# A two-layer hybrid encoder step on eight cores: two counts of a top-k search moved ahead of the attention, the takeover moved to its seventh step, and one chunk's low part shared by two engines

## The chip, the cores and the metric

The kernel runs as one program on all eight NeuronCores of one Trainium2 chip. Each core works on its own tiles of the sequence and exchanges nothing with the others. The metric is the device time of the slowest core, in microseconds (us), and the median over runs counts.

## What is computed

The reference is one step of a streaming encoder of two layers on 1024 prompt frames and 64 sample frames, all in float32. Cut to what matters here:

```
# layer 0, branch A: sparse attention, the keys are picked by an indexer
rel   = relu(einsum('btnd,bsd->btns', iq, ik))
score = where(admissible, einsum('btns,btn->bts', rel, iw), -inf)
sel_score, sel = lax.top_k(score, min(256, L // 4))
p     = softmax(q @ k[sel].T / 8);  out_a = p @ v[sel]
# layer 0, branch B: each frame attends to its own and the 8 previous chunks of 64, plus a bias by distance
# layer 1: sliding window of 128 with sinks
h = h + concat(out_a, out_b) @ w_out
h = h + (silu(rmsnorm(h) @ w1_gate) * (rmsnorm(h) @ w1_up)) @ w2      # after every layer
```

## The kernel before

Each core owns a tile of 128 query rows (tile 0, "own", slot 7 of 8 key slots) and computes the tile before it as well (tile 1, "halo", slot 6), since the second layer needs it.

**Split products.** Weights and activations are each split into a high part in the matmul's reduced float32 and a low part that holds the rest, and a product is three matmuls (high by high, low by high, high by low; lines 671 to 673). Weights come in chunks of at most 128 x 2048 through a ring of four buffers. For a chunk, SyncE loads `raw`, ScalarE copies it to `w_hi` (`split_hi`, line 401), and the low part `w_lo = raw - w_hi` (`lo_part`, line 406) is made by GpSimd alone or, for the chunks that `shared` names, by GpSimd and VectorE in parts (`pool_share`, `split_lo_rest`). TensorE waits in `wait_split` for both parts. Chunks 2 and 3 are the two halves (k = 0 to 3 and 4 to 7) of the indexer's query projection.

**Projection of layer 0.** `project` runs over 26 units, numbered u: units 0 to 7 are "ikv" (indexer key, key, value) for the eight slots, 8 and 9 are "iq" for the own and the halo tile, 10 to 15 "bk", 16 to 21 "bv", 22 and 23 "bq", 24 and 25 "aq". After unit u TensorE turns (transposes) the result of unit u-2. VectorE sums squares (`sums`, line 1402), scales and rotates a unit (`finish`, lines 1445 to 1472), and merges cached keys (`blend`, line 1486). GpSimd makes the reciprocal square roots (`rstd`, lines 1210 and 1213), the rotation tables (`tables`, line 1193) and, in `biased` (lines 1259 and 1260), the sum of mask and bias for branch B. ScalarE squares (`squares`, line 950), moves the turned blocks out of PSUM (`turned_out`, line 974) and scales the bias once (line 1040), after unit 23.

**The search.** The top-k of a row is found as a threshold: 16 rounds on the upper half of a score's bits, 16 on the lower, each a count over the row of scores that reach the bound, a comparison with the rank, and a new bound. Then come six final operations (above, left, equal, scan, choose, mask; lines 1382 to 1392) that turn the threshold into a mask of 0 or -1e30 written over the scores. The halo tile's search is VectorE's alone. The own tile's search is begun on ScalarE (`own_items`: line 991 a count, 994 and 996 the small steps, 1007 the distance that leaves bf16 in the upper half) and finished on VectorE: item `merge` of tile 0 (line 1378) joins the halves and waits for ScalarE's distance, ScalarE's lower counts wait for that merge, and item `take_over` (line 1380) takes the bound over from ScalarE when all of ScalarE's 26 items are done. In both versions ScalarE does 16 upper and 8 lower counts, VectorE the last 8 bits and the final operations.

**Who runs the search when.** Three tables of numbers set it. `ITEMS_AFTER` gives VectorE's items after each unit, `OWN_AFTER` ScalarE's. In the attention VectorE does `ITEMS_PER_STEP` = 5 in each step and ScalarE `OWN_PER_STEP` = 1 in each of the first seven steps and the rest in the eighth.

**Attention of layer 0.** Sixteen steps n, each of two heads: 0 to 3 branch B on the own tile, 4 to 7 branch B on the halo tile, 8 to 11 branch A on the halo tile, 12 to 15 branch A on the own tile. In a step TensorE makes the logits (line 746, `s_banks`), times values for step n-2 (line 791) and transposes the probabilities of step n-1 (line 774). VectorE's `mask_logits` (line 1631) adds bias or mask, scales, and finds the maximum, one instruction a head, and its search items follow in the same queue. ScalarE does the exponentials (line 1066) and moves the transposed probabilities out (line 1082). The logits of step n+1 overwrite the bank that `mask_logits(n)` reads. Before step 8 the halo search has to be complete, before step 12 the own search: whatever is left of it runs there in one piece,

```
for j, done in ((2, HALO_ITEMS), (3, len(SEARCH))):
    if layer == 0 and n == plan.first[j]:
        topk_items(max(0, done - items[0]))
```

In steps 8 to 11 ScalarE and GpSimd also split the four chunks of the output projection, which follows the attention. After it come the feed-forward part and the whole of layer 1, where TensorE is busy most of the time.

## Time and profile before

| | |
|---|---|
| median of the runs | 793.39 us |
| profiled execution, its own time | 793.01 us |
| its span, first to last instruction, slowest core (core 3) | 791.2 us |
| spans of the eight cores | 783.7 to 791.2 us |
| TensorE busy | 702.5 us (89%) |
| VectorE busy | 513.9 us (65%) |
| GpSimd busy | 494.5 us (62%) |
| ScalarE busy | 414.6 us (52%) |
| mean granted TensorE clock, core 3 | 0.950 |

Times in the rows below are microseconds from the span's start on core 3. A row of the timeline gives start, duration, engine, line, operation, tiles and shapes, the count xN that was merged into it, and in brackets how long the engine was idle just before it and which instruction ended that. PE is TensorE, DVE is VectorE, ACT is ScalarE, POOL is GpSimd. The granted clock is 1.00 at 2.4 GHz and 0.50 at 1.2 GHz.

### The profile page before, as it was taken

What the parts mean: (1) busy time and instruction counts of PE and PEld (TensorE: products, weight loads), DVE (VectorE), ACT (ScalarE), POOL (GpSimd) and SP (SyncE); (2) the same over time, 40 slices, a digit from 0 to 9 for tenths busy, and PEclk for the clock granted to TensorE, in tenths of its full rate; (3) what the DMA queues carried; (4) which work ended last, traced back from release to release, by engine and by line L of the source; (5) the groups of instructions that cost most, each with busy time, mean ns of one, the idle gap of its engine ahead of it and who ended that gap; (6) DMA issues with size and microseconds to landing.
All of it is one profiled execution on the core that took longest, in us unless ns stands there. A gap on an engine that the chain in (4) does not pass through costs nothing.

```text
span 791.2 us, 12117 instructions; the slowest of 8 cores (783.7 to 791.2 us)
## 1 busy us (share of the span) xinstructions
PE 702.5 (89%) x4402; PEld 595.7 (75%) x4402; DVE 513.9 (65%) x1032; ACT 414.6 (52%) x688; POOL 494.5 (62%) x508
## 2 busy tenths in 40 slices
PE   1996999999779689899999999997674969999998
PEld 1995745888556457688888888885553869999998
DVE  3674478999896951857656654554745377999642
ACT  5632355775699754544444434442477345565442
POOL 3478621617863800568888878878424168999884
PEclk9998999999899989989999999999977679999999
DMA  8933900009001200635545435574021145776582
GB/s 229 279 134 112 296 35 0 28 2 324 1 1 58 103 2 1 212 141 202 210 164 193 146 120 190 166 248 173 0 107 55 54 142 196 256 263 214 195 243 73
DMA packets 21627, 110.09 MB, mean 139 GB/s; under 512 B 2880, under 2 KB 5184, under 8 KB 12480
## 3 DMA queue, kind: packets, MB, share of 16 engines
q1 hardware_dynamic: 19552, 107.68, 40.6%
q10 hardware_dynamic: 2016, 1.64, 0.6%
q8 instruction: 35, 0.57, 0.3%
q14 instruction: 24, 0.20, 0.1%
HBM read 107.02 MB, written 2.29 MB: 138 GB/s over the span
## 4 chain that ended last, share of the span: by engine, by line
PE 71%; ACT 8%; DVE 7%; issue 3%; POOL 2%; DVEq 0%; POOLq 0%; ACTq 0%
PE bank L822 13%; PE s_banks L822 13%; PE bank L823 6%; PE s_banks L823 6%; PE s_banks L671 4%; PE s_banks L673 4%; PE s_banks L672 4%; PE s_banks L746 3%; PE bank L791 3%; ACT w_hi L401 3%; PE bank L774 2%; PE bank L650 2%; PE s_banks L821 2%; ACT PT L1082 1%; POOL w_lo L406 1%
## 5 line engine op out<-in xcount | busy, mean ns | idle before, releaser
L406 POOL TENSOR_TENSOR w_lo<-raw,w_hi 128x320 fp32r<-128x320 f32 (+5 forms) x328 | 347.4, 1087 | 155.3 <-ACT w_hi L401 154.2
L401 ACT ACTIVATE w_hi<-raw 128x2048 fp32r<-128x2048 f32 (+3 forms) x102 | 175.4, 1719 | 157.3 <-PE s_banks L821 66.3
L406 DVE TENSOR_TENSOR w_lo<-raw,w_hi 128x768 fp32r<-128x768 f32 (+5 forms) x92 | 113.0, 1228 | 56.9 <-ACT w_hi L401 56.9
L822 PE MATMUL s_banks<-xg_hl,w_hi 128*128 128x512 f32 (+1 forms) x420 | 135.9, 380 | 10.8 <-DVE x L1666 10.8
L823 PE MATMUL s_banks<-xg_hl,w_lo 128*128 128x256 f32 (+1 forms) x420 | 110.7, 263 | 0.0
L822 PE MATMUL bank<-h_hl,w_hi 128*128 128x512 f32 (+1 forms) x336 | 103.7, 372 | 0.0
L822 PEld LDWEIGHTS s_banks<-xg_hl,w_hi 128*128 128x128 f32 x420 | 81.6, 194 | 19.8 <-issue 11.3
L671 PE MATMUL s_banks<-w_hi,act_hi 128*128 128x512 f32 (+1 forms) x192 | 76.7, 400 | 21.6 <-POOL w_lo L406 21.1
L823 PE MATMUL bank<-h_hl,w_lo 128*128 128x256 f32 (+1 forms) x336 | 87.0, 259 | 0.0
L823 PEld LDWEIGHTS s_banks<-xg_hl,w_lo 128*128 128x128 f32 x420 | 82.2, 196 | 1.3
L673 PE MATMUL s_banks<-w_lo,act_hi 128*128 128x512 f32 (+1 forms) x192 | 73.1, 381 | 0.0
L672 PE MATMUL s_banks<-w_hi,act_lo 128*128 128x512 f32 (+1 forms) x192 | 73.0, 380 | 0.0
L822 PEld LDWEIGHTS bank<-h_hl,w_hi 128*128 128x128 f32 x336 | 63.2, 188 | 7.4
L671 PEld LDWEIGHTS s_banks<-w_hi,act_hi 128*128 128x128 f32 x192 | 39.0, 203 | 37.0 <-issue 27.2
L823 PEld LDWEIGHTS bank<-h_hl,w_lo 128*128 128x128 f32 x336 | 63.9, 190 | 0.4
L822 PE MATMUL bank<-xg_hl,w_hi 128*128 128x512 f32 (+1 forms) x196 | 61.7, 372 | 0.0
L823 PE MATMUL bank<-xg_hl,w_lo 128*128 128x256 f32 (+1 forms) x196 | 50.8, 259 | 0.0
L1365 DVE TENSOR_SCALAR_CACHE_REDUCE flags<-score,ranking 128x896 bf16<-128x896 int16 (+2 forms) x40 | 46.9, 1172 | 1.3
L1210 POOL TENSOR_SCALAR head_rstd<-head_ss,tok_eps 128x8 f32<-128x8 f32 (+2 forms) x24 | 8.1, 337 | 63.1 <-DVE head_ss L1402 62.5
L1300 POOL TENSOR_TENSOR h_hl<-f_h,h_hl 128x256 fp32r<-128x256 f32 (+1 forms) x44 | 45.9, 1044 | 0.0
L1082 ACT ACTIVATE PT<-bank 128x512 f32<-128x512 f32 (+1 forms) x72 | 33.9, 541 | 17.9 <-PE bank L774 17.8
L673 PEld LDWEIGHTS s_banks<-w_lo,act_hi 128*128 128x128 f32 x192 | 38.6, 201 | 5.5
(207 smaller groups left out, 1474.3 us busy)
## 6 DMA issues: line engine op xcount, KB each, us to landing
raw<-in_w SPq DMA_DIRECT2D x66, 1024.0 KB, 5.5
raw<-in_w SPq DMA_DIRECT2D x32, 704.0 KB, 4.1
x_stage<-in_x_slots SPq DMA_DIRECT2D x8, 512.0 KB, 8.3
raw<-in_w SPq DMA_DIRECT2D x2, 656.0 KB, 10.4
consts<-in_consts SPq DMA_DIRECT2D x1, 1033.5 KB, 14.5
bias<-in_bias SPq DMA_DIRECT2D x1, 1028.0 KB, 7.5
score<-in_a_mask SPq DMA_DIRECT2D x1, 1024.0 KB, 5.1
kT_b<-in_cache_b_kT SPq DMA_DIRECT2D x1, 1024.0 KB, 10.6
```

What stands on the lines that cost most here:

```text
L401: act.activation(w_hi[i % RING][:, 0:w], raw[i % RING][:, 0:w], ACT.Copy).then_inc(hi_made, 1)
L406: return eng.tensor_tensor(w_lo[i % RING][:, c0:c1], raw[i % RING][:, c0:c1], w_hi[i % RING][:, c0:c1].bitcast(F32), ALU.subtract)
L671: pe.matmul(out, x_hi(k), hi, start=(k == 0), stop=False)
L672: pe.matmul(out, x_lo(k), hi, start=False, stop=False)
L673: mm = pe.matmul(out, x_hi(k), lo, start=False, stop=(k == KT - 1))
L746: mm = pe.matmul(dst[:, c:c + w], query(job, pair, r), keys(job, pair, r, c // P, w), start=True, stop=True)
L791: mm = pe.matmul(bank(6)[64 * half:64 * half + 64, P * place_:P * place_ + q], values(job, pair, half, b), PT[:, c:c + q], start=(b == 0), ...
L822: pe.matmul(out[:, 0:2 * n], hi, x_hl[:, :, 0:n], start=first, stop=False)
L823: return pe.matmul(out[:, 0:n], lo, x_hl[:, 0, 0:n], start=False, stop=False)
L1082: act.activation(dst, src, ACT.Copy).then_inc(s.pt_out, 1)
L1300: pool.tensor_tensor(h_hl[:, u, 1, 0:n], f_h[:, u % 2, 0:n], h_hl[:, u, 0, 0:n].bitcast(F32), ALU.subtract).then_inc(h_lo_made, 1)
L1365: ins = dve.tensor_scalar(flags, src, b_, None, ALU.is_ge, ALU.add, accum_out=at_least[:, ts])
```

## The change

It has three parts. Chunk 3 becomes one of the shared chunks: GpSimd makes its first half after unit 6, VectorE its second half, in `project` after `sums(6)` and ahead of `blend(4)`; GpSimd's second piece after unit 7 is gone. ScalarE does one more count after each of units 18 and 20, two fewer items after unit 22 and two after unit 23, so that its first two lower counts stand ahead of the attention and its last is done in step 5; the own tile's merge moves up by one VectorE slot (three items). VectorE starts with `take_over` in step 6, gives the search 5 items in steps 6 and 7 and 6 in steps 8 to 10, and has the last three final operations in step 11, so that nothing is left before step 12.

```
-SEARCH += bits_of(1, False, range(15, 8, -1)) + [("merge", 0, None)] + bits_of(1, False, range(8, -1, -1)) + finals_of(1)
+SEARCH += bits_of(1, False, range(15, 9, -1)) + [("merge", 0, None)] + bits_of(1, False, range(9, -1, -1)) + finals_of(1)
-ITEMS_PER_STEP = 5
+ITEMS_AT_STEP = [5] * 8 + [6] * 4
-OWN_AFTER = {13: 1, 14: 1, 15: 1, **{u: 2 for u in range(16, 22)}, 22: 3}
-OWN_PER_STEP = 1
+OWN_AFTER = {13: 1, 14: 1, 15: 1, **{u: 2 for u in range(16, 22)}, 18: 3, 20: 3, 22: 1, 23: 2}
+OWN_LAST_STEP = 5

         def shared(i):
-            return i < 2 or 4 <= i < 8 or i >= UP[0]
+            return i < 2 or 3 <= i < 8 or i >= UP[0]
         def pool_share(i):
...
+            if i == 3:
+                return CHUNKS[i] // 2

# ScalarE, attention
-                        own_items(OWN_PER_STEP if n < plan.first[2] - 1 else len(OWN_SEARCH))
+                        own_items(1 if n < OWN_LAST_STEP else len(OWN_SEARCH))
# GpSimd, projection
-                    if layer == 0 and 4 <= u < 8:
+                    if layer == 0 and u == 6:
+                        lo_part(pool, 3, 0, pool_share(3)).then_inc(lo_made, 1)
+                    if layer == 0 and 4 <= u < 6:
# VectorE, projection
+                    if layer == 0 and u == 6:
+                        split_lo_rest(dve, 3)
                     if layer == 0 and last_unit(0, 0) <= u < last_unit(0, 0) + 4:
# VectorE, attention
-                        topk_items(min(ITEMS_PER_STEP, HALO_ITEMS - items[0]) if n < plan.first[2] else ITEMS_PER_STEP)
+                        until = HALO_ITEMS if n <= OWN_LAST_STEP else len(SEARCH)
+                        topk_items(min(ITEMS_AT_STEP[n], until - items[0]))
```

The new lines shift the line numbers after them: in the changed kernel VectorE's 1365 to 1392 read 1369 to 1396, and 1631 reads 1637.

VectorE around unit 6, before (line 1402 is `sums(6)`, line 1486 the two halves of `blend(4)`):

```order
L1334 TENSOR_SCALAR tok_eps<-tok_var 128x2
L1335 TENSOR_SCALAR tok_idx<-tok_rstd 128x2
L1336 TENSOR_SCALAR tok_cached<-tok_rstd,consts 128x2
L1402 TENSOR_REDUCE head_ss<-p_sq 128x3
L1486 SCALAR_TENSOR_TENSOR ikT<-s_banks,consts,ikT 128x128
L1486 SCALAR_TENSOR_TENSOR kT_a<-s_banks,consts,kT_a 128x128
```

The same place on VectorE in the changed kernel:

```order
L1338 TENSOR_SCALAR tok_eps<-tok_var 128x2
L1339 TENSOR_SCALAR tok_idx<-tok_rstd 128x2
L1340 TENSOR_SCALAR tok_cached<-tok_rstd,consts 128x2
L1406 TENSOR_REDUCE head_ss<-p_sq 128x3
L406 TENSOR_TENSOR w_lo_82<-raw_74,w_hi_78 128x1024
L1490 SCALAR_TENSOR_TENSOR ikT<-s_banks,consts,ikT 128x128
L1490 SCALAR_TENSOR_TENSOR kT_a<-s_banks,consts,kT_a 128x128
```

One subtraction of 1024 columns now stands ahead of the blend, in whose buffer of PSUM TensorE's next turn writes.

ScalarE after units 22 and 23, before (1007 is the distance, the `p_sq` rows are the squares of units 23 and 24, 1040 scales the bias):

```order
L1007 ACTIVATE score<-score,ranking 128x1024
L950 ACTIVATE p_sq<-s_banks 128x512
L932 DMA out_bv<-v_b 128x512
L1040 ACTIVATE bias<-bias 128x2056
L950 ACTIVATE p_sq<-bank 128x512
L974 ACTIVATE qT_b<-s_banks,ranking 128x512
```

ScalarE at the same place in the changed kernel:

```order
L1009 ACTIVATE score<-score,ranking 128x1024
L952 ACTIVATE p_sq<-s_banks 128x512
L934 DMA out_bv<-v_b 128x512
L993 ACTIVATE own_flags,ranking<-score,ranking 128x1024
L996 ACTIVATE ranking<-ranking 128x1
L998 ACTIVATE ranking<-ranking 128x1
L993 ACTIVATE own_flags,ranking<-score,ranking 128x1024
L996 ACTIVATE ranking<-ranking 128x1
L998 ACTIVATE ranking<-ranking 128x1
L1042 ACTIVATE bias<-bias 128x2056
L952 ACTIVATE p_sq<-bank 128x512
L976 ACTIVATE qT_b<-s_banks,ranking 128x512
```

Two counts now stand between the squares of unit 23 and the scaling of the bias, which the squares of unit 24 follow.

VectorE between the own tile's last count and step 12, before (1382 to 1392 are the six final operations):

```order
L1382 TENSOR_SCALAR flags,ranking<-score,ranking 128x1024
L1384 TENSOR_SCALAR ranking<-ranking,consts 128x1
L1386 TENSOR_SCALAR flags<-score,ranking 128x1024
L1388 SCALAR_TENSOR_TENSOR mask_cum<-flags 128x1024
L1390 SCALAR_TENSOR_TENSOR mask_cum<-mask_cum,ranking,score 128x1024
L1392 TENSOR_SCALAR score<-mask_cum,ranking 128x1024
L1631 ISA L,neg_max<-s_banks,score 128x1024
```

VectorE between the same operations in the changed kernel:

```order
L1386 TENSOR_SCALAR flags,ranking<-score,ranking 128x1024
L1388 TENSOR_SCALAR ranking<-ranking,consts 128x1
L1390 TENSOR_SCALAR flags<-score,ranking 128x1024
L1637 ISA L,neg_max<-s_banks,score 128x896
L1637 ISA neg_max 128x1
L1637 ISA L,neg_max<-s_banks,score 128x896
L1637 ISA neg_max 128x1
L1392 SCALAR_TENSOR_TENSOR mask_cum<-flags 128x1024
L1394 SCALAR_TENSOR_TENSOR mask_cum<-mask_cum,ranking,score 128x1024
L1396 TENSOR_SCALAR score<-mask_cum,ranking 128x1024
L1637 ISA L,neg_max<-s_banks,score 128x1024
```

The first three final operations now stand ahead of step 11's two maskings, and only scan, choose and mask between those and step 12.

## Rows read from the trace of the kernel before

**Rows 1.** Who waited for whom, TensorE, 60 to 340 us: total, times, longest
```profile
PE s_banks L746 <- DVE neg_max L1631: 15.3, 5, 9.7
PE s_banks L671 <- POOL w_lo L406: 5.2, 1, 5.2
```
**Rows 2.** Timeline of TensorE around unit 8
```profile
65.03 0.44 PE L637 MATMUL s_banks<-consts,p_out 128*64 128x128 f32 x4 [1.48 <-DVE kT_a L1486]
...
68.11 0.39 PE L673 MATMUL s_banks<-w_lo,act_hi 128*128 128x512 f32 x1
73.66 0.80 PE L671 MATMUL s_banks<-w_hi,act_hi 128*128 128x512 f32 x1 [5.17 <-POOL w_lo L406]
...
79.08 0.45 PE L637 MATMUL s_banks<-consts,p_out 128*64 128x128 f32 x4
```
**Rows 3.** Timeline of GpSimd, the two halves of chunk 3
```profile
65.74 2.42 POOL L406 TENSOR_TENSOR w_lo<-raw,w_hi 128x1024 fp32r<-128x1024 f32 x1
...
71.27 2.34 POOL L406 TENSOR_TENSOR w_lo<-raw,w_hi 128x1024 fp32r<-128x1024 f32 x1
```
**Rows 4.** Timeline of VectorE in the same stretch
```profile
68.04 0.95 DVE L406 TENSOR_TENSOR w_lo<-raw,w_hi 128x768 fp32r<-128x768 f32 x1
...
72.92 1.50 DVE L406 TENSOR_TENSOR w_lo<-raw,w_hi 128x768 fp32r<-128x768 f32 x1
```
**Rows 5.** Timeline of ScalarE, from unit 23 to step 1 of the attention
```profile
187.90 1.92 ACT L1040 ACTIVATE bias<-bias 128x2056 f32<-128x2056 f32 x1 [0.44 <-DVEq L1421]
192.25 0.60 ACT L950 ACTIVATE p_sq<-bank 128x512 f32<-128x512 f32 x1 [2.42 <-PE bank L673]
...
210.71 1.14 ACT L991 ACTIVATE own_flags<-score,ranking 128x1024 uint8<-128x1024 f32 x1
...
212.29 0.29 ACT L996 ACTIVATE ranking<-ranking 128x1 f32<-128x1 f32 x1
```
**Rows 6.** Timeline of VectorE at unit 22 and at the masking of step 1
```profile
187.47 1.14 DVE L1365 TENSOR_SCALAR_CACHE_REDUCE flags<-score,ranking 128x896 bf16<-128x896 f32 x1
...
208.21 0.82 DVE L1631 CUSTOM_DVE_ANT_0 L<-s_banks,added 128x640 f32<-128x640 f32 x1
```
**Rows 7.** Timeline of GpSimd, the last reciprocal root ahead of the attention
```profile
200.58 1.67 POOL L1213 TENSOR_TENSOR head_rstd<-head_rstd,neg_half 128x8 f32<-128x8 f32 x1
```
**Rows 8.** Timeline of VectorE, steps 5 to 12
```profile
230.90 2.02 DVE L1388 TENSOR_TENSOR_SCAN mask_cum<-flags 128x896 f32<-128x896 bf16 x1
...
234.14 1.58 DVE L1392 TENSOR_SCALAR score<-mask_cum,ranking 128x896 f32<-128x896 f32 x1
...
245.46 1.09 DVE L1631 CUSTOM_DVE_ANT_0 L<-s_banks,score 128x896 f32<-128x896 f32 x1 [5.01 <-PE bank L774]
...
263.93 1.09 DVE L1631 CUSTOM_DVE_ANT_0 L<-s_banks,score 128x896 f32<-128x896 f32 x1 [0.39 <-PE bank L774]
...
265.19 1.28 DVE L1365 TENSOR_SCALAR_CACHE_REDUCE flags<-score,ranking 128x1024 bf16<-128x1024 f32 x1
...
267.01 1.28 DVE L1365 TENSOR_SCALAR_CACHE_REDUCE flags<-score,ranking 128x1024 bf16<-128x1024 f32 x1
...
273.57 3.23 DVE L1388 TENSOR_TENSOR_SCAN mask_cum<-flags 128x1024 f32<-128x1024 bf16 x1
276.83 1.28 DVE L1390 SCALAR_TENSOR_TENSOR mask_cum<-mask_cum,ranking,score 128x1024 f32<-128x1024 f32 x1
278.15 0.75 DVE L1392 TENSOR_SCALAR score<-mask_cum,ranking 128x1024 f32<-128x1024 f32 x1
```
**Rows 9.** Timeline of GpSimd, the last splits of the output projection's chunks
```profile
264.30 10.35 POOL L406 TENSOR_TENSOR w_lo<-raw,w_hi 128x512 fp32r<-128x512 f32 x8
```
**Rows 10.** Timeline of TensorE, the logits of steps 13 and 14
```profile
280.23 4.39 PE L746 MATMUL s_banks<-kT_a,qT_a 64*128 64x512 f32 x8 [9.71 <-DVE neg_max L1631]
...
288.80 2.52 PE L746 MATMUL s_banks<-kT_a,qT_a 64*128 64x512 f32 x8
```
**Rows 11.** Busy time by stretch: us, then PE, PEld, DVE, ACT, POOL busy, clock, DMA share, GB/s
```profile
246.00:270.00 24.00, 23.16 (x194) 16.51 (x194) 21.96 (x49) 22.89 (x38) 16.87 (x14) 1.00 0.26 89
```

## The prediction

> **What bounds the kernel now.** I read the busy shares first: TensorE is busy for 89% of the span, so a change elsewhere pays only where it ends a wait of TensorE. The second view is who waited for whom, for TensorE in the stretch of layer 0 up to the output projection. Two causes stand out [rows 1]. One is a single wait of 5.2 us for GpSimd's low part; the other is 15.3 us in five waits for VectorE's masking, of which one alone is 9.7 us. Both have their cause in the stretch that the change touches. The third view, the timelines, shows them in place.
>
> The first wait lies inside unit 8 [rows 2]. Its first twelve matmuls end at 68.5, its second twelve need chunk 3, and GpSimd makes the second half of that chunk's low part only at 71.27 to 73.61, behind other work [rows 3]. TensorE starts again at 73.66 and at a longer spacing: the last twelve matmuls take from 73.66 to 79.08, the first twelve took from 65.48 to 68.5.
>
> The second wait lies at step 12. From 265.19 VectorE works off the eleven search items that were left over, up to 278.90, and only then masks step 12 [rows 8]. TensorE stood idle for 9.71 us, from 270.52 to 280.23, and its next eight logit matmuls took 4.39 us, where the same eight take 2.52 us a step later [rows 10]. What TensorE waits for at the start is VectorE, and VectorE is in turn held by nothing: it is simply given too much in one place.
>
> **Term 1, chunk 3.** GpSimd's second piece (2.34 us) goes, VectorE gains one subtraction of 1024 columns. Its price from 768 columns: 0.95 us alone and 1.50 us beside busy GpSimd [rows 4], times 1024/768, is 1.27 to 2.0 us. I take 1.3, as GpSimd does only small things there. This piece stands ahead of the blend that TensorE's turn before unit 8 waited for (1.48 us idle, ended by that blend) [rows 2], so unit 8 starts later by the whole piece. GpSimd's first half ends at 68.16 [rows 3], about a microsecond later if the two engines hinder each other; the second twelve matmuls would ask for it at 69.8. So the wait goes, and nothing else is late in unit 8. Without a wait 24 matmuls take 5.6 us from 65.48, at the spacing of the first twelve, and end at 71.1. Against 79.08 that is 8.0 earlier, less 1.3: **a gain of 6.7 us**. Bounds: 8.0, if the turn hadn't waited, and 5.0, if the piece costs 2.0 us and GpSimd's half comes a microsecond late. TensorE is fully busy in the units behind it, so I carry the gain on unchanged.
>
> Here a rule of the Trainium skill fits. In SBUF — State Buffer, section "SBUF: two separate sides", it says that VectorE and GpSimd share one pair of ports, which an instruction with two SBUF inputs holds to its end while the other engine stands. The trace agrees: 1.50 us against 0.95 us for one shape [rows 4]. By that rule term 1 would be the 5.0 us of its lower bound only if both sides lose at once.
>
> **Term 2, two counts ahead of the attention.** ScalarE's first lower count needs the own tile's merge. That merge now stands where a count stands at 187.47 [rows 6]; at 1.28 us, the price of the choose, an operation of the same kind and width [rows 8], it is done at 188.75. A count with its small steps is 1.87 us (210.71 to 212.58) [rows 5], two of them and the bias scaling of 1.92 us end at 194.4. The squares of unit 24 started at 192.25 [rows 5], so they are 2.15 us late. What follows them in a chain is VectorE's sum, GpSimd's root, the two bias sums of step 0, GpSimd's last root (to 202.25) [rows 7], VectorE's rotation of unit 25, five search items, and the masking of step 1 at 208.21 [rows 6], for which TensorE waited. Some 0.3 us of gaps in that chain absorb a little: **a loss of 1.8 us**. Bounds: 0, if the chain has slack that I don't see, and 3.8, if both counts come through in full. The two counts that leave steps 6 and 7 give nothing back, because step 8's masking waited 5.01 us for TensorE's transposes [rows 8] and not for ScalarE. The extra counts after units 18 and 20 fall into stretches where ScalarE waits for TensorE, and cost nothing.
>
> **Term 3, nothing left before step 12.** In the times of before, without terms 1 and 2:
> - Steps 6 and 7 get ten items, some 3.3 and 2.4 us on VectorE. They fit ahead of step 8's masking at 245.46, behind that 5.01 us wait. I add 0.2 us.
> - A round of count, comparison and bound is 1.82 us (265.19 to 267.01) [rows 8], so six items are 3.64. Step 8: two maskings of 1.09 and the inverse (about 2.7 us), then six items, so step 9 is masked at 252.0. Step 9: two maskings, the scaling, six items; step 10 is masked from 258.4. Step 10: one round, then above and equal at about a count's 1.3 each and a small step, together 4.75; step 11 is masked from 265.2 to 267.4, where before its second masking ended at 265.0 [rows 8]. Each masking comes later than before, by 0.5 to 2.4 us, and TensorE follows 1.7 us late: its transposes of step 11 end at 272.2 instead of 270.5.
> - Step 11: scan, choose, mask. Alone they are 2.3 (2.02 us for 896 columns, times 1024/896), 1.28 and 0.75, with gaps 4.4. But GpSimd splits chunks without a pause from 264.30 to 274.65, eight pieces of 1.3 us [rows 9], and these three are of the kind that stands still beside it: the scan took 3.23 us while GpSimd's last piece ran, and the mask took 1.58 us for 896 columns where 1024 took 0.75 alone [rows 8]. I add 0.7 us for the scan and 1.1 us each for choose and mask: 7.3 us. Step 12 is masked at 274.7, and TensorE has its logits of step 13 at 276.0 instead of 280.23.
>
> **A gain of 4.2 us.** Bounds: 6.9, if the three pay nothing to GpSimd (4.4 plus small waits), and 2.5, if every piece costs a full one and steps 9 to 11 pay as well.
>
> **Term 4, the clock.** The eight logit matmuls after the long wait took 1.9 us more than a step later [rows 10]. With an idle time of 3.8 instead of 9.7 us the clock may hold or not; no row shows an idle time of that length. I take half: **a gain of 0.9 us**, bounds 0 and 3.0 (some cores lay longer at 1.2 GHz than core 3).
>
> **The sum** against the profiled execution's own 793.01 us (span 791.2, so 1.8 lie around it; the median of the runs is 0.4 higher): 793.0 - 6.7 + 1.8 - 4.2 - 0.9 = **783.0 us**, 1.3% less. From the layer's output projection on, nothing is changed. About 2% is what a measurement of this kernel can tell from no change, so this counts as within it.
>
> **Rivals.**
> - **The final operations run free and the clock holds.** For it: GpSimd's chain may have shifted so that its gaps fall under the scan. Against it: its eight pieces follow one another without a pause [rows 9]. The time is 793.0 - 6.7 + 1.8 - 6.9 - 1.9 = 779.3, and with a term 2 of nothing and the larger clock gain 776.4, which is over 2%.
> - **The start of the attention pays more.** ScalarE's counts wait for a merge that VectorE reaches late, since VectorE runs behind TensorE in units 20 to 23; each microsecond goes down the chain of term 2, and TensorE, with little to do in steps 0 and 1, goes on at 1.2 GHz. With term 2 at 3.8 plus 1.9 (the clock's price in rows 10) and term 3 at its lower bound the time is 793.0 - 6.7 + 5.7 - 2.5 = 789.5. Against it: the merge is a queue place earlier than before.
> - **Slower: the low clock spreads over steps 8 to 11.** These four steps now have a masking that comes late, so TensorE gets a wait in each. They ran at 1.00 with TensorE busy for 23.16 of 24.00 us [rows 11]. At 1.2 GHz the logits alone go from 2.52 to 4.39 us [rows 10], a factor of 1.7; on 5.8 us of work in a step that is 4.2 us more, and over steps 8 to 11 16.8. The time would be 783.0 + 16.8 = 799.8, slower than before. It decides from the third such step on: two cost 8.4, and 10.0 is the gain. Against it: the same stretch had waits for maskings already and kept 1.00. The Trainium skill tells of a kernel in which waits that come back each round drop the array's clock each round (TensorE: Matmul & The Clock Gate, "HAM oscillation — how this bites in real kernels"); the row at 1.00 doesn't show it here.
> - **The change does nothing for the end:** both waits go and come back elsewhere, at units 10 to 16 for chunks 4 to 7. For it: GpSimd's next splits follow at once. Against it: they too start earlier, by 1.3 to 2.3 us. About 791.
>
> **How the numbers follow.** My forecast has 0.56, the free final operations 0.18, the costly start 0.17, the change without effect 0.05, the slower rival 0.04. Faster by over 2% (below 777.2) needs nearly everything of the first rival: 0.08. Slower by over 2% (above 808.9) needs more than the slower rival's price: 0.02. Within 2%: 0.90. The range takes in most of the first and the third case: 777 to 789.5.
>
> **What would show it.** The 5.17 us wait in unit 8 gone, with a subtraction of 1.3 us on VectorE ahead of the blend; the squares of unit 24 about 2 us later after unit 24's end than now, and the masking of step 1 likewise; two maskings of step 11 between the final operations; scan, choose and mask at over 6.5 us together; TensorE's idle time before the logits of step 13 at 3 to 4.5 instead of 9.71 us. I am wrong if a wait for chunks 4 or 5 appears in unit 10, if that idle time is still over 7 us, or if the granted clock of steps 8 to 11 is well under 1.00.

## The result, and the profile after

The changed kernel took 784.16 us (median of ten runs; 793.27 for the kernel before beside it): a ratio of 0.989, 95% interval 0.987 to 0.991. That is a gain of 1.1%, clear of no change, and less than 2%. All ratios here compare undisturbed runs; on some executions the cores of one die ran at a lower clock for their whole span, which lifts a few medians and is left out. The profiled execution took 789.63 us, more than the median, because of one core, number 1. The view of the cores shows it:

```profile
core 1: 787.8 us, clock 0.948
core 2: 775.2 us, clock 0.960
core 3: 780.7 us, clock 0.950
```

The time is that of the slowest of eight cores, and these now differ by up to 12.6 us. I therefore read the stages on all eight. The table is made from the TensorE timelines: each stage's length in us, the mean over eight cores, with "g n" for the start of the logits of step n.

| stage | before | after | by what |
|---|---|---|---|
| wait for the turn ahead of unit 8 | 0.91 (0 or 1.5) | 1.86 (1.1 or 2.6) | +0.94; 1.1 on like cores: VectorE's half of chunk 3 |
| unit 8 | 13.19 | 6.57 | -6.62: the wait in it is gone |
| end of unit 8 to g0 | 120.33 | 120.28 | TensorE is busy throughout |
| g0 to g2 | 9.74 | 11.34 | +1.60 |
| g2 to g8 | 31.94 | 32.43 | +0.49: no experiment separates its cause |
| g8 to g12 | 23.53 | 25.63 | +2.10 |
| g12 to g13 | 15.69 | 8.61 | -7.08: nothing left before step 12 |
| g13 to g14 | 9.74 | 10.64 | +0.90: the clock; 9.71 in a second execution of the changed kernel (below) |
| g14 to the output projection | 20.75 | 20.76 | |
| from there to the end | 481.29 | 481.04 | |

**Who waited for whom.** TensorE, 57 to 320 us, core 3: total, times, longest.

```profile
PE s_banks L748 <- DVE neg_max L1637: 8.8, 6, 2.2
PE s_banks L639 <- DVE kT_a L1490: 2.6, 1, 2.6
```

The wait for the masking was 15.3 us in five [rows 1]. It is 8.8 us in six, none over 2.2 us. The wait for GpSimd's low part has no row any more; the turn ahead of unit 8 waits longer instead.

**Unit 8.** TensorE on core 3, whose clock fell here:

```profile
61.15 0.44 PE L639 MATMUL s_banks<-consts,p_out 128*64 128x128 f32 x4 [2.62 <-DVE kT_a L1490]
61.60 0.65 PE L673 MATMUL s_banks<-w_hi,act_hi 128*128 128x512 f32 x1
...
65.33 0.40 PE L673 MATMUL s_banks<-w_hi,act_hi 128*128 128x512 f32 x1
...
68.83 0.44 PE L639 MATMUL s_banks<-consts,p_out 128*64 128x128 f32 x4
```

VectorE, same core:

```profile
59.27 1.22 DVE L406 TENSOR_TENSOR w_lo<-raw,w_hi 128x1024 fp32r<-128x1024 f32 x1
60.40 0.34 DVE L1490 SCALAR_TENSOR_TENSOR ikT<-s_banks,consts,ikT 128x128 f32<-128x128 f32 x1
```

The second twelve matmuls no longer wait [rows 2]. The new subtraction takes 1.22 us, and by 1.14 us the turn waits longer (2.62 against 1.48). The matmuls up to 65.0 take 0.63 to 0.65 us where one takes 0.40 behind them: the clock was at 1.2 GHz from 61.6 to about 65. Four cores (1, 3, 4 and 7) had the long wait and the fall, and unit 8 took 7.2 to 8.2 us there; the other four waited 1.1 us, and it took 5.66.

**The start of the attention.** ScalarE on core 3:

```profile
178.23 1.15 ACT L993 ACTIVATE own_flags<-score,ranking 128x1024 uint8<-128x1024 f32 x1 [1.09 <-DVE score L1382]
...
180.16 1.15 ACT L993 ACTIVATE own_flags<-score,ranking 128x1024 uint8<-128x1024 f32 x1
...
181.97 1.91 ACT L1042 ACTIVATE bias<-bias 128x2056 f32<-128x2056 f32 x1
183.78 0.57 ACT L952 ACTIVATE p_sq<-bank 128x512 f32<-128x512 f32 x1
```

The squares of unit 24 follow the counts and the scaling without a gap; before, ScalarE had waited 2.42 us for TensorE ahead of them [rows 5].

**The end of the search.** VectorE on core 3, steps 8 to 12:

```profile
237.56 1.09 DVE L1637 CUSTOM_DVE_ANT_0 L<-s_banks,score 128x896 f32<-128x896 f32 x1 [2.92 <-PE bank L776]
...
255.29 1.71 DVE L1390 TENSOR_SCALAR flags<-score,ranking 128x1024 bf16<-128x1024 f32 x1
...
257.94 1.08 DVE L1637 CUSTOM_DVE_ANT_0 L<-s_banks,score 128x896 f32<-128x896 f32 x1
258.95 2.57 DVE L1392 TENSOR_TENSOR_SCAN mask_cum<-flags 128x1024 f32<-128x1024 bf16 x1
261.55 2.12 DVE L1394 SCALAR_TENSOR_TENSOR mask_cum<-mask_cum,ranking,score 128x1024 f32<-128x1024 f32 x1
263.70 1.64 DVE L1396 TENSOR_SCALAR score<-mask_cum,ranking 128x1024 f32<-128x1024 f32 x1
265.38 1.23 DVE L1637 CUSTOM_DVE_ANT_0 L<-s_banks,score 128x1024 f32<-128x1024 f32 x1
```

GpSimd beside it, where before it had done the same eight pieces in 10.35 us [rows 9]:

```profile
256.40 13.93 POOL L406 TENSOR_TENSOR w_lo<-raw,w_hi 128x512 fp32r<-128x512 f32 x8
```

TensorE, the logits of steps 12, 13 and 14:

```profile
258.07 2.99 PE L748 MATMUL s_banks<-kT_a,qT_a 64*128 64x512 f32 x8 [0.85 <-DVE neg_max L1637]
...
266.67 4.92 PE L748 MATMUL s_banks<-kT_a,qT_a 64*128 64x512 f32 x8 [2.16 <-DVE neg_max L1637]
...
278.21 2.54 PE L748 MATMUL s_banks<-kT_a,qT_a 64*128 64x512 f32 x8
```

Scan, choose and mask stand alone between two maskings, 6.4 us long. TensorE's idle time is 2.16 instead of 9.71 us [rows 10], and yet its logits behind it take 4.92 us. The stretches by busy time show where the low clock lies (us, then PE, PEld, DVE, ACT, POOL busy, clock, DMA share, GB/s); core 2 first, then core 3:

```profile
267.00:279.00 12.00, 11.09 (x88) 7.37 (x90) 7.57 (x13) 7.80 (x14) 4.76 (x5) 1.00 0.01 1
```

```profile
267.00:279.00 12.00, 12.00 (x59) 8.07 (x60) 4.87 (x9) 4.77 (x10) 3.33 (x3) 0.59 0.01 1
```

In the same 12 us core 2 did 88 matmuls and core 3 did 59, busy all the time: the clock fell here on seven cores, and not on core 2. Its step 13 took 7.32 us, core 3's 11.54. The falls are seen best side by side. Granted clock in stretches of 4 us, from 224 to 280, put together from the view by stretch:

```
core   224  228  232  236  240  244  248  252  256  260  264  268  272  276
 0    1.00 1.00 1.00 1.00 1.00 1.00 1.00 1.00 1.00 1.00 1.00 0.94 0.50 0.70
 1    1.00 1.00 1.00 1.00 1.00 0.80 0.50 0.84 1.00 1.00 1.00 1.00 1.00 0.64
 2    1.00 0.76 0.81 1.00 1.00 1.00 1.00 1.00 1.00 1.00 1.00 1.00 1.00 1.00
 3    1.00 0.63 0.95 1.00 1.00 1.00 1.00 1.00 1.00 1.00 0.82 0.50 0.50 0.90
 6    1.00 1.00 1.00 1.00 0.83 0.74 1.00 1.00 1.00 1.00 1.00 0.74 0.50 0.90
```

Cores 4, 5 and 7 go as core 3. Each core has one or two falls in this stretch, and at three places: with the logits of step 7 (cores 2, 3, 4, 5 and 7), of step 9 (1 and 6) and of step 13 (all but 2). At each of them TensorE has just waited for a masking, 2.16 us ahead of step 13 and as follows ahead of steps 7 and 9 on core 3, which fell at the first and held at the second:

```profile
227.05 2.09 PE L748 MATMUL s_banks<-kT_b,qT_b 64*128 64x512 f32 x8 [1.92 <-DVE neg_max L1637]
...
238.71 2.78 PE L748 MATMUL s_banks<-kT_a,qT_a 64*128 64x512 f32 x8 [1.33 <-DVE neg_max L1637]
```

### The profile page after: what moved, and what is told of

It reads as the page before. It is cut to its first block, busy times and chain, and to the rows that moved or that the text cites. A ratio compares the mean times of both kernels' runs of the same rounds, so it can differ in the third digit from the quotient of the medians.

```text
span 787.8 us, 12119 instructions; the slowest of 8 cores (775.2 to 787.8 us)
## 1 busy us (share of the span) xinstructions
PE 708.7 (90%) x4402; PEld 599.5 (76%) x4402; DVE 517.0 (66%) x1033; ACT 415.4 (53%) x688; POOL 497.1 (63%) x507
## 3 DMA queue, kind: packets, MB, share of 16 engines
q10 hardware_dynamic: 2016, 1.64, 0.6%
HBM read 107.02 MB, written 2.29 MB: 139 GB/s over the span
## 4 chain that ended last, share of the span: by engine, by line
PE 64%; DVE 12%; ACT 9%; issue 3%; POOL 3%; DVEq 0%; POOLq 0%; ACTq 0%
PE bank L824 14%; PE s_banks L824 13%; PE bank L825 6%; PE s_banks L825 6%; PE bank L793 3%; PE s_banks L748 3%; DVE flags L1369 3%; ACT w_hi L401 3%; PE s_banks L673 3%; PE s_banks L675 2%; PE s_banks L674 2%; PE bank L652 2%; PE bank L776 2%; PE s_banks L823 2%; ACT PT L1084 2%
```

## The experiments

Each kernel ran beside the kernel before. Stage lengths are means over the eight cores of one profiled execution, unless a core is named. Where the clock falls differs from one execution of a kernel to the next, so in steps 8 to 11 and from step 13 to 14 a difference of about 1 us between two such means shows nothing.

**The two parts by themselves.** First chunk 3 in the kernel before, the search as it was:

```
-            return i < 2 or 4 <= i < 8 or i >= UP[0]
+            return i < 2 or 3 <= i < 8 or i >= UP[0]
...
+                    if layer == 0 and u == 6:
+                        split_lo_rest(dve, 3)
```

> The kernel before with the edit of chunk 3 alone. Theory: the two parts of the change are separate, and this one carries the larger share: unit 8 takes 5.7 to 8.2 us in place of 13.2, every later stage stays as it was before (9.7 from the logits of step 0 to those of step 2, 23.5 in steps 8 to 11, 15.7 from step 12 to step 13), 6.6 us less in all, ratio 0.990 to 0.993. Rival: the weights of the projection set the pace after unit 8, and the gain is given back in the 120.3 us between unit 8 and the attention, ratio 0.998 to 1.000.

Ratio 0.993 (0.991 to 0.995). Unit 8 took 6.57 us, the stretch to the attention 120.26, steps 8 to 11 23.54, step 12 to 13 15.70: as the theory had it, and the rival falls. One stage did not stay as it was: step 13 to 14 took 10.83 us instead of 9.74, behind the same wait of 9.7 us. Six cores took 11.5 us there, against three before. On core 3 the turn ahead of unit 8 waits 1.10 us for the blend, the lesser of the two lengths that it has in the changed kernel:

```profile
62.55 0.44 PE L639 MATMUL s_banks<-consts,p_out 128*64 128x128 f32 x4 [1.10 <-DVE kT_a L1490]
```

The other part is the changed kernel with the opposite edit.

> The changed kernel with chunk 3 as in the kernel before. Theory: the search alone gives 2.5 to 3.5 us (ratio 0.996): +1.6 from step 0 to step 2, +1.4 to +2.1 in steps 8 to 11, -7.1 from step 12 to step 13, +0.9 from step 13 to step 14; the turn before unit 8 waits 1.5 us or less on every core, as it did before the change. Rival: the late start of the attention comes from chunk 3, which lets the projection end 6.6 us earlier and its transfers fall elsewhere; then the stretch from step 0 to step 2 takes 9.7 here and the search alone gives 4 to 5 us (ratio 0.994).

Ratio 0.996 (0.995 to 0.998). Unit 8 took 12.98 us, steps 0 and 1 11.69 (11.34 in the changed kernel), so the late start belongs to the search and not to chunk 3, and this rival falls too. The two parts together give 0.7% and 0.4%, the whole 1.1%: they add.

**VectorE's half behind the blend.**

```
-                    if layer == 0 and u == 6:
-                        split_lo_rest(dve, 3)
...
                     blend(layer, u - 2)
+                    if layer == 0 and u == 6:
+                        split_lo_rest(dve, 3)
```

> The changed kernel with VectorE's half of chunk 3 behind the blend of unit 4. Theory: the piece in front of the blend is what makes TensorE wait 2.6 us for the turn ahead of unit 8 on four cores and lets the clock fall there: the wait goes back to 1.5 us or less, unit 8 takes 5.7 us on nearly every core (mean 5.7 to 6.2 instead of 6.6, the start of unit 8 about 1 us earlier on those four), 1 to 2 us less in all. Rival: the half that is now late by the 0.5 to 1 us of the blend becomes what unit 8 waits for, and unit 8 takes 6.5 to 8 us on every core, no gain over the changed kernel.

Ratio 0.9875 (0.986 to 0.989), not told apart from the changed kernel. Half of the theory held: the turn ahead of unit 8 waited 1.5 us or not at all, and unit 8 took the same 6.60 to 6.65 us on every core, with no fall of the clock. But a new wait of 0.65 us stood in its middle on each. TensorE and GpSimd, core 3:

```profile
67.68 0.50 PE L673 MATMUL s_banks<-w_hi,act_hi 128*128 128x512 f32 x1 [0.65 <-POOL w_lo L406]
```

```profile
65.23 2.40 POOL L406 TENSOR_TENSOR w_lo<-raw,w_hi 128x1024 fp32r<-128x1024 f32 x1
```

GpSimd's half ends at 67.63, and that, not VectorE's (over at 64.56), is what unit 8 waits for once it starts a microsecond earlier. So 1.1 us ahead of unit 8 went and 0.95 (6.61 - 5.66) came back in it, as the rival had it in kind, though with the other engine's half; only against a core whose clock had fallen is unit 8 shorter, by 0.6 to 1.6 us.

**One count behind the squares of unit 24.**

```
-OWN_AFTER = {13: 1, 14: 1, 15: 1, **{u: 2 for u in range(16, 22)}, 18: 3, 20: 3, 22: 1, 23: 2}
+OWN_AFTER = {13: 1, 14: 1, 15: 1, **{u: 2 for u in range(16, 22)}, 18: 3, 20: 3, 22: 1, 23: 1, 24: 1}
```

> The changed kernel with the second of the two counts behind the squares of unit 24 instead of ahead of them. Theory: it is ScalarE's queue (two counts of 1.9 us and the bias scaling of 1.9 us ahead of the squares of unit 24) that pushes unit 24's squares, then GpSimd's powers and additions, and so the start of the attention: steps 0 and 1 take 9.7 to 10.2 us instead of 11.3, 1.2 to 1.6 us less in all, nothing else moves. Rival: the loss is from the additions of GpSimd and the clock, whose fall at the start of the attention is there before the change too; then the stretch stays at 11.3 us within 0.3.

Steps 0 and 1 took 9.60 us on every core: the whole loss of the changed kernel, and 0.1 more. ScalarE on core 3 shows the squares ahead of the second count:

```profile
181.69 1.15 ACT L993 ACTIVATE own_flags<-score,ranking 128x1024 uint8<-128x1024 f32 x1 [1.06 <-DVE score L1382]
...
183.50 1.91 ACT L1042 ACTIVATE bias<-bias 128x2056 f32<-128x2056 f32 x1
185.47 0.60 ACT L952 ACTIVATE p_sq<-bank 128x512 f32<-128x512 f32 x1
...
186.53 1.15 ACT L993 ACTIVATE own_flags<-score,ranking 128x1024 uint8<-128x1024 f32 x1
```

The ratio was 0.9868 (0.985 to 0.988), and the mean span 2.9 us under that of the changed kernel's first profiled execution, but only 0.7 under that of its second; the stage shows the gain and the total hardly does. One thing moved that the theory kept still: on four cores the clock fell within steps 8 to 11 (27.4 to 27.6 us, 25.6 where it held) and not in step 13 (7.3 us there). The changed kernel's second execution has such a core too, so the edit need not be the cause.

**GpSimd's late splits.** In the changed kernel's program GpSimd splits the third and fourth output chunk in steps 10 and 11. I moved both to step 12.

```
+OUT_SPLITS_AT = [{8: (0,), 9: (1,), 12: (2, 3)}, {2 * k: (k,) for k in range(4)}]
...
-                    if out_chunk_at(layer, n) is not None:
-                        split_lo(pool, out_chunk_at(layer, n))
+                    for i in OUT_SPLITS_AT[layer].get(n, ()):
+                        split_lo(pool, OUT[layer] + i)
```

> The changed kernel with GpSimd's splits of the third and fourth output chunk behind step 11 (in step 12) instead of in steps 10 and 11. Theory: VectorE's scan, choosing and masking take 6.4 us because GpSimd's subtractions run beside them; without these they take 4.2 to 4.8, the copy behind them 0.4 instead of 1.2, so step 12 to step 13 takes 6.2 to 7.0 us instead of 8.6, and where the clock then does not fall, step 13 to 14 takes 7.3 instead of 10.5: 2 to 4 us less than the changed kernel, ratio 0.983 to 0.987. Rival: the three operations are slow by themselves at 1024 columns (the halo's scan took 2.0 us at 896, with little of GpSimd beside it); then step 12 to 13 stays at 8.6 within 0.5, and the later splits bring nothing, or cost up to 2 us in the stretch from step 14 to the output projection.

Nothing happened: ratio 0.989, step 12 to 13 8.61 us, and GpSimd ran the same eight pieces at 258.51 for 13.94 us on core 0. The edit was the wrong one, and this run tests neither theory: nothing between the two places in GpSimd's queue waits for a step, so the place in its program does not set the time. Such an order needs a wait as well, put ahead of the two moved splits:

```
+                        if i == 2 and layer == 0:
+                            pool.wait_ge(s.logit, 2 * n + 2)
```

> The changed kernel with GpSimd's splits of the third and fourth output chunk held back by a wait until step 12 has been masked. In the run with the splits moved in GpSimd's program alone they ran at the same time as ever, since GpSimd waits there for ScalarE's high parts and for no step. Theory: scan, choosing and masking are stretched by GpSimd beside them and take 4.2 to 5.0 us in place of 6.3; step 12 to 13 takes 6.6 to 7.3 us instead of 8.6, and the fall of the clock behind it comes on fewer cores (step 13 to 14 under 9 us in the mean, 10.5 after the change). Rival: the scan at 1024 columns takes 2.6 us and the choosing 2.1 by themselves; step 12 to 13 stays within 0.5 us of 8.6.

VectorE on core 3, with GpSimd's pieces held back to 269.15:

```profile
262.28 2.28 DVE L1395 TENSOR_TENSOR_SCAN mask_cum<-flags 128x1024 f32<-128x1024 bf16 x1
264.59 1.28 DVE L1397 SCALAR_TENSOR_TENSOR mask_cum<-mask_cum,ranking,score 128x1024 f32<-128x1024 f32 x1
265.91 0.75 DVE L1399 TENSOR_SCALAR score<-mask_cum,ranking 128x1024 f32<-128x1024 f32 x1
```

```profile
269.15 10.11 POOL L407 TENSOR_TENSOR w_lo<-raw,w_hi 128x512 fp32r<-128x512 f32 x8 [9.37 <-DVE neg_max L1640]
```

4.4 us instead of 6.4, and GpSimd's eight pieces 10.11 instead of 13.93: each side had paid for the other. Step 12 to 13 took 6.58 us, step 13 to 14 7.32 on all eight cores. TensorE does not wait ahead of the logits of step 13 at all. The ratio, 0.985 (0.980 to 0.989), says less than the stages: in this execution the granted clock from the output projection to the end was 0.90 to 0.91 on every core, and that stretch took 489 to 493 us (0.94 to 0.95 and 479 to 482 us in the executions before), and the kernel before beside it took over 798 us in ten of its eleven runs.

**The search divided differently.**

```
-ITEMS_AT_STEP = [5] * 8 + [6] * 4
+ITEMS_AT_STEP = [5] * 7 + [8, 6, 7, 3, 2]
```

> The changed kernel with the items of its search divided 5, 8, 6, 7, 3, 2 over steps 6 to 11 instead of 5, 5, 6, 6, 6, 3. Theory: what is left in the last step sets the wait before the logits of step 13, and VectorE has 2.3 us of idle time in step 7: only choosing and masking (3.8 us) stand behind step 11, step 12 to 13 takes 6.2 to 7.0 us instead of 8.6, steps 8 to 11 grow by 0.5 to 1.2, 1 to 2 us less in all. Rival: VectorE has no idle time from step 8 on, so what is moved forward delays the masking there by as much: steps 8 to 11 grow by 2 to 3 us, and where the clock falls in them by more; no gain, or up to 2 us of loss.

This was the largest single gain: ratio 0.982 (0.980 to 0.985). It rests on two runs, of 778.0 and 779.5 us. VectorE on core 3:

```profile
257.02 3.25 DVE L1392 TENSOR_TENSOR_SCAN mask_cum<-flags 128x1024 f32<-128x1024 bf16 x1
260.19 1.06 DVE L1637 CUSTOM_DVE_ANT_0 L<-s_banks,score 128x896 f32<-128x896 f32 x1
261.18 1.08 DVE L1637 CUSTOM_DVE_ANT_0 L<-s_banks,score 128x896 f32<-128x896 f32 x1
262.19 1.46 DVE L1394 SCALAR_TENSOR_TENSOR mask_cum<-mask_cum,ranking,score 128x1024 f32<-128x1024 f32 x1
263.69 1.66 DVE L1396 TENSOR_SCALAR score<-mask_cum,ranking 128x1024 f32<-128x1024 f32 x1
```

TensorE, the logits of steps 12 and 13:

```profile
261.31 2.99 PE L748 MATMUL s_banks<-kT_a,qT_a 64*128 64x512 f32 x8 [0.30 <-DVE neg_max L1637]
267.69 2.73 PE L748 MATMUL s_banks<-kT_a,qT_a 64*128 64x512 f32 x8
```

With 3.1 us of final operations behind step 11 TensorE does not wait ahead of step 13, the clock holds there on all eight cores, and step 13 to 14 takes 6.92 us instead of 10.64. Step 12 to 13 took 6.38 us. Steps 8 to 11 took 25.73 us on all eight cores: 0.8 more than in the changed kernel where its clock held, but with no fall in them. The wait and the clock's price went with one edit, which the expectation had not counted on: it said 1 to 2 us, the ratios differ by some 5.5.

GpSimd's wait on top of it:

> The changed kernel with the items 5, 8, 6, 7, 3, 2 of the sixth run and GpSimd's wait of the eighth. Theory: with the choosing and masking taken forward, GpSimd's late splits cut them from 3.1 to about 2.1 us, and step 12 to 13 goes from 6.4 to 5.0 to 5.9 us; ratio 0.980 to 0.982. Rival: TensorE sets that stretch by then (its logits, products and transposes of a step with 1024 columns take 6.3 us of its time in step 14), the stretch stays at 6.2 to 6.4, and nothing is gained over the sixth run.

Step 12 to 13 stayed at 6.38 us on all eight cores, step 13 to 14 at 6.92: the rival. TensorE sets both by then, and a shorter chain on VectorE is worth nothing. The ratio was 0.983 (0.978 to 0.987).

**All of it together.** The four edits above, GpSimd's without the wait.

> The changed kernel with all four edits: the blend first, one count behind the squares of unit 24, GpSimd's two output splits in step 12, the items 5, 8, 6, 7, 3, 2. Theory: the gains add, since they lie in separate stretches but for the last two: 9.6 us from step 0 to step 2, 24.0 to 24.8 in steps 8 to 11, 5.0 to 6.2 from step 12 to 13, 7.3 to 8.5 from 13 to 14, 4 to 7 us less than the changed kernel, ratio 0.980 to 0.984. Rival: each fall of the clock costs some 3 us wherever it comes, and one or two per core come in the attention whatever is taken out of the waits, so that the slowest of eight cores keeps them: ratio 0.985 to 0.988.

Ratio 0.9805 (0.979 to 0.982): in the theory's range, but not told apart from the items alone, and the stages say why. Steps 0 and 1 took 9.60 us, step 12 to 13 6.38, step 13 to 14 6.92, but steps 8 to 11 took 29.46 on six cores, against 25.73 on cores 1 and 3, which had fallen earlier (35.16 and 33.04 us in steps 2 to 7, 31.1 on the fastest). The mean, 28.5, is well over the theory's 24.0 to 24.8; the rival's fall per core, at some 3 us, did come. TensorE on core 0, then its stretch:

```profile
239.07 3.36 PE L749 MATMUL s_banks<-kT_a,qT_a 64*128 64x512 f32 x8 [1.33 <-DVE neg_max L1638]
...
248.48 2.29 PE L749 MATMUL s_banks<-kT_a,qT_a 64*128 64x512 f32 x8
```

```profile
240.00:248.00 8.00, 8.00 (x42) 5.75 (x41) 5.06 (x15) 4.52 (x8) 4.85 (x4) 0.57 0.00 0
```

The clock falls behind a wait of 1.33 us, at the logits of step 9. The same wait is in the run with the items alone, and there it did not fall, having fallen a little earlier, behind the wait of 1.92 us ahead of the logits of step 7 (which wait for the masking of step 6). So the repair was made one tile earlier too, where the halo's scan, choose and mask stand together:

```
-ITEMS_AT_STEP = [5] * 7 + [8, 6, 7, 3, 2]
+ITEMS_AT_STEP = [5, 6, 5, 6, 4, 2] + [5, 8, 6, 7, 3, 2]
```

> The combined kernel without the move of GpSimd's splits (which did nothing), and with the halo's search divided over steps 0 to 5 as 5, 6, 5, 6, 4, 2 in place of 5, 5, 5, 5, 5, 3. Theory: the same repair works one tile earlier: the wait of 1.9 us ahead of the logits of step 6 goes, the clock does not fall in steps 6 to 9, and steps 2 to 11 take 57.5 to 59.5 us together in the mean instead of 60.7 (7 of 8 cores lost 3.7 us to the clock in steps 8 to 11 there, the eighth in step 7); ratio 0.975 to 0.979. Rival: VectorE has no idle time in steps 0 to 4, so the items taken forward delay the masking in those; steps 2 to 7 grow by 1 to 3 us, the clock still falls once per core, and the ratio stays at 0.980 to 0.982.

Steps 2 to 7 took 30.17 us instead of 32.18, steps 8 to 11 26.36 on all eight cores: 56.5 us together, less than the theory had, and on none of the cores did the clock fall from step 3 to the end of the attention. (At its start it is low for some microseconds on all of them, as it was in the kernel before.) The expectation says "the wait ahead of the logits of step 6" and "7 of 8 cores"; it is the wait at step 7, and six cores. The ratio was 0.979, but with an interval of 0.975 to 0.983, for the reason given at GpSimd's wait: six cores took 489 to 492 us behind the output projection, at a granted clock of 0.90 to 0.91. So it ran again, with the changed kernel, on another chip:

> The tenth kernel once more, beside the changed kernel on one chip, since in its first measurement the work behind the attention was 8 to 11 us longer on six cores than in any other run. Theory: the attention's gain (11.5 us in the mean over the cores against the changed kernel, up to the output projection) shows in the time once that stretch is as it is elsewhere: 771 to 775 us, ratio 0.972 to 0.978 to the kernel before. Rival: what follows the attention is longer because of the shorter attention, and the longer stretch of 488 us comes again in every run: 780 to 783 us, ratio 0.984 or more.

> The changed kernel itself, once more, on the chip of the run before this. Both theories: 783 to 785 us, ratio 0.988 to 0.991; the clock falls on some cores in unit 8 and on all or nearly all of them once in steps 5 to 13.

The tenth kernel: ratio 0.976 (0.974 to 0.978), from three runs of 773.6 to 774.6 us. The changed kernel: 0.989 (0.987 to 0.990), from four of 782.8 to 784.9. The stretch behind the output projection was 481.0 us, so the shorter attention does not bring the long one with it: the theory held, and the rival falls. Waits of TensorE on core 3, 57 to 320 us, and the logits of steps 7 and 13, which no longer wait:

```profile
PE s_banks L748 <- DVE neg_max L1637: 5.4, 6, 2.0
```

```profile
223.55 1.94 PE L748 MATMUL s_banks<-kT_b,qT_b 64*128 64x512 f32 x8
...
261.09 2.73 PE L748 MATMUL s_banks<-kT_a,qT_a 64*128 64x512 f32 x8
```

And one row for core 0 from step 3 to beyond step 13, at full clock throughout:

```profile
206.00:278.00 72.00, 66.58 (x555) 46.99 (x554) 60.67 (x116) 61.33 (x122) 43.95 (x37) 1.00 0.13 45
```

This version beats both kernels: 2.4% under the one before, and 1.3% under the changed one, with the same work done.

## Why the prediction was right, and where not

It said 783.0 us, a gain of 10.0, and 784.2 was measured. That the total is so near is in part luck: terms 1 and 4 promised too much, by 1.0 us and by 0.9 to 1.8, and term 3 promised 0.8 too little. The time is that of the slowest core, whose median fell by 9.1 us, while the mean span of the eight cores fell by 7.4 between the two profiled executions. The mean over eight cores is the fair measure for each term.

**Term 1, chunk 3: right in kind, 6.7 predicted, 5.7 measured** (6.62 in unit 8, less 0.94 ahead of it). VectorE's half cost 1.22 us and the turn 1.1 (1.3 predicted), and where the clock held unit 8 was done in 5.66 us (5.6 predicted). What the sum had not allowed for is the clock: on four cores the turn's wait grew from 1.5 to 2.6 us, the clock fell behind it, and unit 8 took 7.2 to 8.2. "So the wait goes, and nothing else is late in unit 8" was true of the data and not of the speed. The experiment with the blend first shows the fall gone with the longer wait.

**Term 2, the counts: 1.8 predicted, 1.60 measured,** and the chain named for it was the right one: with one count behind the squares of unit 24 all of it came back. The remark that steps 6 and 7 get nothing back for the two counts holds as well; steps 2 to 7 grew by 0.5.

**Term 3, nothing before step 12: 4.2 predicted, 5.0 measured** (g8 to g13, from 39.22 to 34.24). The three final operations took 6.4 us instead of 7.3. The share that GpSimd takes was over-estimated: alone they are 4.4, as predicted and as the run with GpSimd's wait shows, so 2.0 and not 2.9 us are its doing. Steps 8 to 11 cost 1.4 us on the five cores whose clock had fallen at step 7 (24.95) and 2.0 on core 0, which had no fall there (25.57), about the 1.7 predicted. TensorE's idle time before the logits of step 13 was 2.2 us instead of the predicted 3.8: 0.9 of that is the three operations, and some 0.6 the maskings of step 11, which came earlier than the sum had them. One reading in the working is off without a consequence: the eleven items left over start at 268.34, not at 265.19; four of step 11's own five stand between.

**Term 4, the clock: a gain of 0.9 predicted; measured a loss of 0.9 in one execution and nothing in the next** (9.74 us before; 10.64 and 9.71 in the two executions of the changed kernel). This is the step that failed, and it had two faults. I took half of the price as if it were even whether the clock held; behind an idle time of 2.2 us it fell on seven of eight cores, and on six of eight the second time. And I took the price, 1.9 us, from the one logit group of rows 10, where a fall costs more: step 13 to 14 takes 7.32 us with the clock held, and before the change it had taken 8.4 to 9.0 us on five cores and 11.5 on three. After it, it took 10.5 to 11.5 on seven. On core 3 the fall became dearer, for behind the short wait the low clock lay over work (12.00 us of 12.00 from 267 to 279), and before the change over idle time for the most part, as this stretch of that kernel on core 3 shows, with 2.29 us of work in 12:

```profile
270.00:282.00 12.00, 2.29 (x7) 1.32 (x7) 11.54 (x17) 2.95 (x6) 4.65 (x4) 0.65 0.00 0
```

A logit group at 1.2 GHz took 4.92 us, and the transposes and products behind it were slow too. But cores 0, 2 and 4 had paid the same 11.5 us before, behind 9.7 us of idle time, so that a short wait makes a fall dearer in general is not shown.

**The rivals and the signs.** The final operations did not run free: they took 6.4 us beside GpSimd's pieces, and the clock fell. The costly start did not come either, since steps 0 and 1 lost 1.6 us and not 5.7. The slower one, a low clock in steps 8 to 11, had 0.04, and as a whole it did not come; but on core 1 it did once, with 28.72 us in these steps instead of 25.57 on core 0 and a granted clock of 0.88, and core 1 set the time of the profiled execution. It was priced wrongly: I let each step fall anew, at 4.2 us a step. What the runs show is single falls, one or two per core in these steps, which cost from 0.4 us (core 6 in steps 8 to 11: 25.99 against 25.57) to 4.2 us (core 3 in step 13). Of the signs two missed: scan, choose and mask took 6.4 us and not over 6.5, and the idle time was 2.2 us and not 3 to 4.5. The Trainium skill tells of a kernel whose clock falls again behind every one of its recurring waits (TensorE: Matmul & The Clock Gate, "HAM oscillation — how this bites in real kernels"); here the trace differs: TensorE waited for a masking six times on core 3, and from step 3 on the clock fell behind two of them. The rival in which both waits come back elsewhere is out: the end of unit 8 to the attention is 120.3 us in every run. That VectorE and GpSimd hinder each other is shown by the run with GpSimd's wait: scan, choose and mask took 2.57, 2.12 and 1.64 us beside GpSimd's pieces, 2.28, 1.28 and 0.75 without. The Trainium skill (SBUF — State Buffer, "SBUF: two separate sides") names two kinds of VectorE's instructions that take the shared pair of ports: those in a two-port mode, and those with two SBUF inputs, the latter only against a GpSimd instruction that reads SBUF. By the rows the mask, with one large input, may be of the first kind: at 0.75 us alone it is the fastest of this width, where a count takes 1.28. No run here tests that.

## What to carry to other kernels

A wait that is made shorter does not bring back the clock by itself, while a wait that is gone did so at steps 7 and 13. Price a fall separately, as the difference of the same step between two cores, and look at more than one execution before you read a gain or a loss of 1 us into it. Where one engine's leftover work stands between two steps, divide it by time and not by count of items, so that the last portion is shorter than the work of the engine that waits; beyond that point nothing more is to be had. And a place in an engine's program sets an order, not a time: what must run later needs a wait.

## What the hardware showed unexpectedly

The clock falls singly, and not only where the longest wait is. It fell behind idle times of 1.3 to 2.6 us, and on other cores it held behind the same ones. Over the fourteen traces, of eight cores each, it fell behind the 9.7 us ahead of step 13 on 16 of 16 cores, behind the 2.2 us there on 38 of 48, and on none of 48 where that wait was gone; behind the 1.9 us ahead of step 7 on 48 of 96; behind the 1.3 us ahead of step 9 on 19 of 112; and behind the 2.6 us ahead of unit 8 on 39 of 40, but on none of 72 where the wait at that place was 1.5 us or less. With the wait ahead of step 13 gone, the fall came at step 7 or 9 on 31 of 32 cores; with that of step 7 gone too, there was none from step 3 to the end of the attention on any of 16 cores, though the 1.33 us ahead of step 9 were still there. Which of several equal waits it takes, and why one core escapes, stays open.

The mutual hindrance of VectorE and GpSimd is uneven: beside GpSimd's subtractions the scan grew by 13%, the choose by 66% and the mask by 119%, the masking, whose first input is in PSUM, not at all (1.08 us with and without), while GpSimd's own piece grew from 1.26 (10.11 / 8) to 1.74 us (13.93 / 8). The price depends on what GpSimd does as well: in the run with the items the same scan took 3.25 us, beside a GpSimd instruction (`o_hl`) that took 3.26 us there and 1.28 in the changed kernel.
